# Third group's scores once per pair in four column tiles, and split passes for the queries of later pairs

## The edit

The keys of the third group that a query can see have the query's residue modulo 16. The scores of this group are now computed for all four residues of 4 at once (third_scores), one product per residue of 16: 10 queries of two heads, padded to 32 columns of weights (PLACE), against 64 keys (DEEP). Four such products go to four groups of 32 columns of the array. They are plain float32, and neither keys nor queries of this group are split any more. All score rows take this padded order, 116 of 128 rows used (SROW), so the first two groups' scores have 128 columns of weights; the probability rows are 520 wide and not 712. A transpose puts the rows back in order by a permutation instead of the identity; the third group's 64 probabilities are written twice side by side, so that one transpose serves where two did. A new step masks the third group's scores once per pair. In pairs 1 to 7 the three query blocks are projected in three split passes; the ring of split weights has 4 buffers instead of 3.

```diff
+PLACE, FILLED = 32, 2 * NQD
+SROW = (SUB - 1) * PLACE + FILLED
 NK0 = RES * L0
 KX0, KX1, KX2 = 0, NK0, NK0 + L1
-NKEY = KX2 + NL
+NKEY = KX2 + DEEP
...
-SPLIT = [PER_HP * hp + b for hp in range(HPAIRS) for b in (K2, K1, K0, V0, V1)]
-PER_HP_SPLIT = len(SPLIT) // HPAIRS
-NRAW, NW = 8, 3
+
+FIRST_SPLIT, NEXT_SPLIT = (K2, K1, K0, V0, V1), (K2, Q2, K1, Q1, K0, Q0, V0, V1)
+SPLIT = [PER_HP * hp + b for hp in range(HPAIRS) for b in (NEXT_SPLIT if hp > 0 else FIRST_SPLIT)]
+NRAW, NW = 8, 4
...
-        IN_PARTS = (0, 2)
+        IN_PARTS = (0,)
+        NQPAD = NG + len(IN_PARTS)
         keys, queries = {}, {}
         for g, n in enumerate((NK0, RES * L1, SEQ)):
-            for table, name, shape in ((keys, "keys", [P, n]), (queries, "queries", [P, RES, NROW])):
+            for table, name, shape in ((keys, "keys", [P, n]), (queries, "queries", [P, RES, SUB * PLACE])):
                 table[g] = [m.sb(f"{name}{g}_{part}", shape, F32R) for part in ("hi", "lo")] if g in IN_PARTS else m.sb(f"{name}{g}", shape)
...
-                    for g, at, k in ((0, KX0, slice(0, NK0)), (1, KX1, slice(s * L1, (s + 1) * L1)), (2, KX2, slice(s * NL, (s + 1) * NL))):
-                        c = S_AT + at
-                        out = bank_s[0:NROW, c:c + k.stop - k.start]
-                        if g in IN_PARTS:
-                            last = three_passes(pe, out, [part[:, s, :] for part in queries[g]], [part[:, k] for part in keys[g]])
-                        else:
-                            last = pe.matmul(out, queries[g][:, s, :], keys[g][:, k], start=True, stop=True)
+                    pe.wait_ge(s_qpad, NQPAD)
+                    hi_lo = [part[:, s, :] for part in queries[0]]
+                    three_passes(pe, bank_s[:, S_AT:S_AT + NK0], hi_lo, [part[:] for part in keys[0]])
+                    last = pe.matmul(bank_s[:, S_AT + KX1:S_AT + KX2], queries[1][:, s, :], keys[1][:, s * L1:(s + 1) * L1], start=True, stop=True)
                     last.then_inc(s_sc, 1)
+
+                def third_scores(hp):
+                    pe.wait_ge(s_rot, NKC * (hp + 1))
+                    pe.wait_ge(s_rotq, NG * (hp + 1))
+                    pe.wait_ge(s_qpad, NQPAD)
+                    wait(pe, s_mask3, hp)
+
+                    for s in range(RES):
+                        for j in range(SUB):
+                            rows = slice(j * PLACE, (j + 1) * PLACE)
+                            at = s * NL + j * DEEP
+                            last = pe.matmul(bank_s[rows, HALF + s * DEEP:HALF + (s + 1) * DEEP], queries[2][:, s, rows], keys[2][:, at:at + DEEP],
+                                             start=True, stop=True)
+                    last.then_inc(s_sc3, 1)
 
                 def transpose(hp, s):
                     at, reader = turn_half(hp, ("p", s))
                     pe.wait_ge(s_norm, 4 * hp + s + 1)
+                    if hp == s == 0:
+                        pe.wait_ge(s_order, 3)
                     pe.wait_ge(*reader)
-                    square = keep.ident[0:NROW, 0:NROW]
+                    square = order[0:SROW, :]
+
                     for i in range(NTILE):
                         size = min(P, KX2 - i * P)
-                        pe.transpose(bank_t[0:size, at + i * NROW:at + (i + 1) * NROW], prob[s][:, i * P:i * P + size], square)
-                    for t in range(NPAIR):
-                        i = NTILE + t
-                        last = pe.transpose(bank_t[:, at + i * NROW:at + (i + 1) * NROW], prob[s][:, KX2 + t * P:KX2 + (t + 1) * P], square)
+                        pe.transpose(bank_t[0:size, at + i * NROW:at + i * NROW + SROW], prob[s][0:SROW, i * P:i * P + size], square)
+                    last = pe.transpose(bank_t[:, at + NTILE * NROW:at + NTILE * NROW + SROW], prob_twice[s][0:SROW, :], square)
...
                     project(hp, CV + 1)
+                    third_scores(hp)
                     scores(hp, 0)
...
-                for hp in range(HPAIRS + 1):
-                    now, before = hp < HPAIRS, hp > 0
-                    n = PER_HP_SPLIT * hp
-                    if now and before:
-                        w.lo_part(pool, n + 2)
-                    if now:
-                        for j in range(NKC):
-                            if j == 2:
-                                w.lo_part(pool, n + 3)
-                            if j == 4:
-                                w.lo_part(pool, n + 4)
-                            rotate(hp, j)
-                        for i in range(5, 7):
-                            w.lo_part(pool, n + i)
+                for hp in range(HPAIRS):
+                    n = SPLIT.index(PER_HP * hp)
+                    low = {2: (n + 4, n + 5), 4: (n + 6, n + 7)} if hp > 0 else {2: (3,), 4: (4,)}
+                    if hp > 0:
+                        w.lo_part(pool, n + 3)
+                    for j in range(NKC):
+                        for i in low.get(j, ()):
+                            w.lo_part(pool, i)
+                        rotate(hp, j)
+                    for i in range(3):
+                        w.lo_part(pool, n + len(NEXT_SPLIT if hp > 0 else FIRST_SPLIT) + i)
...
+                def mask_third(hp):
+                    dve.wait_ge(s_sc3, hp + 1)
+                    wait(dve, s_tr, 4 * hp)
+                    to = cols(prob[0], KX2, (RES, NKEY + P), (DEEP, 1))
+                    source = bank_s[:, HALF:HALF + RES * DEEP].rearrange("p (s n) -> p s n", s=RES)
+                    dve.tensor_tensor(to, source, keep.mask12[:, L1:].unsqueeze(1).broadcast_to([P, RES, DEEP]), ALU.add).then_inc(s_mask3, 1)
+
                 def mask_and_max(hp, s):
                     n = 4 * hp + s
                     dve.wait_ge(s_sc, n + 1)
                     wait(dve, s_tr, n - 3)
-                    dve.tensor_tensor(prob[s][:, 0:KX1], bank_s[0:NROW, S_AT:S_AT + KX1], keep.mask0[:, (RES - 1 - s) * L0:(2 * RES - 1 - s) * L0], ALU.add)
-                    dve.tensor_tensor(prob[s][:, KX1:NKEY], bank_s[0:NROW, S_AT + KX1:S_AT + NKEY], keep.mask12[:], ALU.add).then_inc(s_mask, 1)
+                    dve.tensor_tensor(prob[s][:, 0:KX1], bank_s[:, S_AT:S_AT + KX1], keep.mask0[:, (RES - 1 - s) * L0:(2 * RES - 1 - s) * L0], ALU.add)
+                    dve.tensor_tensor(prob[s][:, KX1:KX2], bank_s[:, S_AT + KX1:S_AT + KX2], keep.mask12[:, 0:L1], ALU.add).then_inc(s_mask, 1)
                     dve.wait_ge(s_mask, n + 1)
+                    dve.wait_ge(s_mask3, hp + 1)
...
-                    dve.tensor_scalar(prob[s][:], prob[s][:], den[s][:], None, ALU.mult).then_inc(s_norm, 1)
+                    dve.tensor_scalar(prob[s][:, 0:KX2], prob[s][:, 0:KX2], den[s][:], None, ALU.mult)
+                    dve.tensor_scalar(prob_twice[s].rearrange("p (a n) -> p a n", a=2), prob[s][:, KX2:NKEY].unsqueeze(1).broadcast_to([P, 2, DEEP]),
+                                      den[s][:], None, ALU.mult).then_inc(s_norm, 1)
```

More of the change, by code:

```diff
@@ L50 @@
 AT0, AT1, ATQ = NL - L0, NL - L1, NL - NQL
+SUB = 4
+DEEP = NL // SUB
+NQD = NQL // SUB
 NROW = 2 * NQL
+PLACE, FILLED = 32, 2 * NQD
+SROW = (SUB - 1) * PLACE + FILLED
 NK0 = RES * L0
 KX0, KX1, KX2 = 0, NK0, NK0 + L1
-NKEY = KX2 + NL
+NKEY = KX2 + DEEP
 S_AT = HALF - KX2
@@ L67 @@
 PTW = NTILE * NROW
-SUB = 4
-DEEP = NL // SUB
 NPAIR = SUB // 2
-NQD = NQL // SUB
 NPL = NPAIR * RES
@@ L248, in attention @@
     NKC = len(KEY_CHUNKS)
-    IN_PART_CHUNKS = [c for c in KEY_CHUNKS if CHUNKS[c][1] != 1]
+    IN_PART_CHUNKS = [c for c in KEY_CHUNKS if CHUNKS[c][1] == 0]
     NKHI = len(IN_PART_CHUNKS)
-    QSTEPS = 5
+    QSTEPS = 4
     NVC, NVCOPY = 1 + RES, 3
@@ L260, in attention @@
         XSLOTS = 5
-        places = m.sb("x_or_values_and_prob", [P, max(XSLOTS * SEQ + RES * P + NL, NVT * P + RES * NKEY + 2 * PTW)])
+        places = m.sb("x_or_values_and_prob", [P, max(XSLOTS * SEQ + RES * P + NL, NVT * P + RES * (NKEY + P) + 2 * PTW)])
         x = [places[:, k * SEQ:(k + 1) * SEQ] for k in range(XSLOTS)]
         values = places[:, 0:NVT * P].rearrange("p (t n) -> p t n", n=P)
-        at_prob, at_probT = NVT * P, NVT * P + RES * NKEY
-        prob = [places[0:NROW, at_prob + s * NKEY:at_prob + (s + 1) * NKEY] for s in range(RES)]
+        at_prob, at_probT = NVT * P, NVT * P + RES * (NKEY + P)
+        prob = [places[:, at_prob + s * (NKEY + P):at_prob + s * (NKEY + P) + NKEY] for s in range(RES)]
+        prob_twice = [places[:, at_prob + s * (NKEY + P) + NKEY:at_prob + (s + 1) * (NKEY + P)] for s in range(RES)]
         probT = places[:, at_probT:at_probT + 2 * PTW].rearrange("p (t n) -> p t n", t=2)
@@ L288, in attention @@
         zsil = m.sb("silu_z", [P, HPAIRS, NQ])
-        top = [m.sb(f"top{s}", [NROW, 1]) for s in range(RES)]
-        bias = [m.sb(f"bias{s}", [NROW, 1]) for s in range(RES)]
-        den = [m.sb(f"den{s}", [NROW, 1]) for s in range(RES)]
+        top = [m.sb(f"top{s}", [P, 1]) for s in range(RES)]
+        bias = [m.sb(f"bias{s}", [P, 1]) for s in range(RES)]
```

(86 more changed lines are left out.)

2 lines of the change are left out of this document (removed).

## The computation

```
WIN_DIL = ((128, 1), (512, 4), (2048, 16))          # three groups of (window, dilation)
h = _rmsnorm(x, pre_norm_g)
proj = h @ w_in                                     # q, k, v of 3 groups x 16 heads x 64, and z
q = _apply_rope(qkv[:, :, 0], cos, sin); k = _apply_rope(qkv[:, :, 1], cos, sin)
for g, (window, dilation) in enumerate(WIN_DIL):    # query t attends to t - j*dilation, j = 0..window/dilation
    o_g, lse_g = _dilated_window_attention(q[:, :, g], k[:, :, g], v[:, :, g], dilation, window // dilation)
o = sum of softmax(lse)[g] * o_g                    # one softmax over the keys of all three groups
y = (o * silu(z)) @ w_out;  x = x + _rmsnorm(y);  x = x + (p @ w_proj) * sigmoid(x @ w_gate)
# the second layer is a gated convolution of 31 taps between projections
```

## Baseline

| | before |
|---|---|
| time, median of 2 runs | 639.76 us (639.49 to 640.04) |
| time of the profiled execution | 640.16 us |
| its span, slowest core | 638.4 us (cores 624.5 to 638.4) |
| TensorE busy, products / weight loads | 613.0 us (96%) / 576.1 us (90%) |
| VectorE busy | 390.8 us (61%) |
| ScalarE busy | 272.9 us (43%) |
| GpSimd busy | 246.7 us (39%) |
| low part of one weight block, GpSimd | 2382 ns, 39 of them |
| high part of one weight block, ScalarE | 1052 ns, 40 of them |

### Profiler output for the unedited kernel

The page is one execution under the profiler, slowest core; times in us unless marked ns, Lnnn a source line. Parts: engine busy times, 40 slices in busy tenths (PEclk is TensorE's granted clock), DMA queues, the critical chain, the costliest instruction groups (busy, mean ns, idle before and its releaser), DMA issues. The chain is left out here.

```text
span 638.4 us, 12220 instructions; the slowest of 8 cores (624.5 to 638.4 us)
## 1 busy us (share of the span) xinstructions
PE 613.0 (96%) x4652; PEld 576.1 (90%) x4652; DVE 390.8 (61%) x928; ACT 272.9 (43%) x683; POOL 246.7 (39%) x245
## 2 busy tenths in 40 slices
PE   2999999999999999999999999999999899999988
PEld 2589999999999999999999989998889898999988
DVE  4666387388388488488488488454551526995332
ACT  5743206306306406406406406247540534885431
POOL 4548245365366256256256256000000102993010
PEclk9999799999999999999999999999999998888878
DMA  8936013313413313413313413364669684667541
GB/s 252 318 104 172 27 56 93 117 45 104 117 40 108 119 41 103 123 38 104 124 38 100 128 33 104 97 174 138 217 214 299 202 249 121 216 191 230 179 134 33
DMA packets 24777, 84.63 MB, mean 133 GB/s; under 512 B 3056, under 2 KB 4752, under 8 KB 24592
## 3 DMA queue, kind: packets, MB, share of 16 engines
q1 hardware_dynamic: 24384, 83.73, 43.1%
q10 hardware_dynamic: 336, 0.13, 0.1%
HBM read 83.33 MB, written 0.52 MB: 131 GB/s over the span
## 5 line engine op out<-in xcount | busy, mean ns | idle before, releaser
L145 PE MATMUL all_bank_p<-layer_h_hi,all_w_hi 128*128 128x336 f32 (+2 forms) x480 | 167.1, 348 | 11.7 <-DVE layer_h_lo L1044 11.7
L146 PE MATMUL all_bank_p<-layer_h_lo,all_w_hi 128*128 128x336 f32 (+2 forms) x480 | 160.8, 335 | 0.0
L147 PE MATMUL all_bank_p<-layer_h_hi,all_w_lo 128*128 128x336 f32 (+2 forms) x480 | 160.8, 335 | 0.0
L193 POOL TENSOR_TENSOR all_w_lo<-all_w_raw,all_w_hi 128x1024 fp32r<-128x1024 f32 x39 | 92.9, 2382 | 115.8 <-ACT all_w_hi L187 115.8
L145 PEld LDWEIGHTS all_bank_p<-layer_h_hi,all_w_hi 128*128 128x128 f32 x480 | 91.4, 190 | 20.0 <-issue 14.2
L147 PEld LDWEIGHTS all_bank_p<-layer_h_hi,all_w_lo 128*128 128x128 f32 x480 | 91.3, 190 | 6.2
L146 PEld LDWEIGHTS all_bank_p<-layer_h_lo,all_w_hi 128*128 128x128 f32 x480 | 91.6, 191 | 5.2
L767 ACT ACTIVATE at_x_or_values_and_prob<-at_x_or_values_and_prob,at_bias 80x712 f32<-80x712 f32 x32 | 28.5, 891 | 144.1 <-DVE at_bias L1002 144.1
L951 DVE TENSOR_TENSOR at_rope_parts_or_mixed<-all_bank_p,all_sin 64x160 f32<-64x160 f32 (+3 forms) x120 | 69.5, 579 | 1.6
L948 DVE TENSOR_TENSOR at_rope_parts_or_mixed<-all_bank_p,all_cos 128x512 f32<-128x512 f32 (+2 forms) x37 | 27.4, 740 | 45.4 <-PE all_bank_p L147 40.1
L493 PE MATMUL all_bank_p<-all_h_queries,all_w_raw 128*128 128x160 f32 x368 | 54.4, 301 | 0.0
(11 more groups left out here) (248 smaller groups left out, 1185.4 us busy)
## 6 DMA issues: line engine op xcount, KB each, us to landing
all_w_raw<-w SPq DMA_DIRECT2D x136, 512.0 KB, 4.9
all_w_raw<-xt SPq DMA_DIRECT2D x8, 512.0 KB, 4.2
at_x_or_values_and_prob<-xk SPq DMA_DIRECT2D x5, 512.0 KB, 9.1
ta_pp_weights<-pw SPq DMA_DIRECT2D x1, 1024.0 KB, 9.0
all_h_queries<-xq SPq DMA_DIRECT2D x1, 640.0 KB, 10.5
all_cos<-xk SPq DMA_DIRECT2D x1, 512.0 KB, 12.0
all_sin<-xk SPq DMA_DIRECT2D x1, 512.0 KB, 13.9
at_deep_prob<-xk SPq DMA_DIRECT2D x1, 512.0 KB, 14.7
```

The costliest lines, as they stand in the source:

```text
L145: pe.matmul(out, lhs[0], rhs[0], start=first, stop=False)
L146: pe.matmul(out, lhs[0], rhs[1], start=False, stop=False)
L147: return pe.matmul(out, lhs[1], rhs[0], start=False, stop=last)
L193: eng.tensor_tensor(self.lo[n % NW][:], self.raw[SPLIT[n] % NRAW][:], f(self.hi[n % NW][:]), ALU.subtract).then_inc(self.s_lo, 1)
```

## Timing with the edit

The kernel needs nearly the same time, 0.47% less.

The kernel took 637.31 us (median of 13 runs, 635.18 to 646.4), the kernel before 640.04 us (median of 12, 638.86 to 641.51 and one of 712.73); the ratio is 0.9953, with a 95% interval of 0.9935 to 0.9971. The profiled execution took 637.31 us. This number cannot be read without the cores' clocks: in most executions of the kernel before, and in few of this one, some cores had a granted TensorE clock of 0.81 through the last 100 us and ended about 12 us later.

What follows compares the result with a forecast made beforehand. TensorE was taken to bound the eight pairs of heads. The sum 639.8 - 5.5 (scores) - 1.5 (transposes) + 6.5 (queries) gave about 639 us, taken as 636 for partly hidden loads, range 616 to 650.

Steps and rivals of the forecast that it cites:

- TensorE's instructions set the time of the pairs: Eight pairs of heads: TensorE, busy for 96% of the span, bounds them; instruction changes there move the end almost one for one.
- The query blocks: Query projections, 21 blocks: 24 split passes limited by weight loads take 2.64 us against 2.22, net plus 0.3 us, 6.5 in all.
- a change of number type that goes: Query blocks: a change of type disappears, taking 0.1 us off each block.
- the loads are partly hidden: Split query passes: if weight loads are partly hidden, as the transposes' are, time falls from 639, to 621 with streaming alone.
- The third group's scores: Pairs' scores: twelve split passes go (1.38 us), sixteen float32 products come (0.7 us); saves 0.7 us a pair, 5.5 in eight.
- The transposes: Transposes of each residue: one fewer, at 116 columns instead of 80, saves 1 to 2 us in all.
- Slack of the other engines: Engines beside TensorE have slack; POOL gains three low parts of 2.38 us a pair, loses two thirds of third-group key rotation.
- The strongest rival: Query blocks: a short split pass takes 278 ns, 4.5 us more a block, kernel some 725 us; slower overall had chance 0.15.

## Afterwards

### Why the prediction was right, and where it was not

The time forecast was 636 us within 616 to 650, and it was 637.3. That the number came so close is luck, since two large errors cancel: the work was forecast to get 4 us shorter and got 7 us longer, and a better clock behind the pairs of heads, which the sum did not have, gave about 10 us back. What did hold is that TensorE's instructions set the time of the pairs: on one core at full clock the part behind them began 7.3 us later.

**The main cause.** The work became 7 us longer and the clock of the last part better. In executions in which all cores kept their clock the kernel before took 629.4 us (median of three) and the kernel after 636.4 us. But in 34 of 37 executions of the kernel before, one to three pairs of neighbouring cores had a mean granted clock of 0.96, which in the profiled executions is 0.81 through the last 100 us, steadily between TensorE's two levels of 1.2 and 2.4 GHz. Such a core ended at 636.8 us where the others ended at 625.2, and so the kernel took 639 to 640 us. The kernel after had such a pair in 4 of 15. What was lost in the pairs of heads came back, and 3 us more, in a part of the kernel that the change doesn't touch. By stretch, on a low and a full core of the kernel before (last numbers: granted clock, share and rate of DMA):

```profile
core 3: us, PE busy (x) PEld busy (x) DVE busy (x) ACT busy (x) POOL busy (x), PEclk, DMA share, GB/s
250.00:430.00 180.00, 178.65 (x1350) 170.05 (x1349) 118.41 (x268) 70.21 (x199) 74.84 (x52) 1.00 0.32 97
520.00:530.00 10.00, 7.51 (x52) 7.11 (x51) 4.66 (x12) 5.54 (x14) 0.00 (x0) 0.94 0.58 167
530.00:540.00 10.00, 10.00 (x67) 10.00 (x67) 5.46 (x21) 3.02 (x11) 1.39 (x4) 0.89 0.41 118
540.00:580.00 40.00, 40.00 (x260) 40.00 (x259) 38.54 (x150) 35.53 (x104) 36.19 (x87) 0.81 0.68 207
...
core 0: us, PE busy (x) PEld busy (x) DVE busy (x) ACT busy (x) POOL busy (x), PEclk, DMA share, GB/s
530.00:540.00 10.00, 10.00 (x75) 10.00 (x74) 6.48 (x25) 4.77 (x15) 3.20 (x8) 0.99 0.50 160
540.00:580.00 40.00, 37.15 (x288) 36.39 (x287) 38.03 (x148) 34.66 (x104) 35.83 (x86) 1.00 0.75 231
```

The last two rows are core 0 in the same execution: same program, clock 1.00, and 288 products from 540 to 580 us where core 3 does 260. Core 3 was fully busy in the ten microseconds before its clock settled at 0.81, but so was core 0. In the kernel after, core 7:

```profile
540.00:580.00 40.00, 39.23 (x295) 38.64 (x294) 35.70 (x138) 32.08 (x96) 32.22 (x77) 1.00 0.73 223
```

The Trainium skill's page "TensorE: Matmul & The Clock Gate" (section "Seeing it yourself") states a peak-current limiter that takes a die to 13/16 of the clock once three of its cores run dense matmuls. The level agrees, 0.8125 against 0.81 here. The unit does not: here cores 2 and 3 were low beside cores 0 and 1 of the same die at full clock. Nor does the moment: from 250 to 430 us, when all eight cores were in the dense pairs, core 3 was busy for 178.65 of 180 us at 1.00. The measurement decides.

**The query blocks: right mechanism, size too small.** The prediction held that a split pass of 160 columns is set by loading its 128 columns of weights and not by its moving side. It was 112 ns a pass against 110 ns forecast from float32 instructions with one moving column (two of them make a product), and with half of the weight columns loaded it fell to 75 ns. By the Trainium skill ("TensorE: Matmul & The Clock Gate", section "LDWEIGHTS (loading the stationary operand)") a load takes its number of columns divided by 1.2 in nanoseconds; for 128 columns that makes 107 ns, an estimate near the measured 112. The transposes below do not follow it: with 128 columns of weights they start 70 to 100 ns apart. But the term was put at 0.3 us a block, 6.5 us in all, and was 0.54 us (2.76 against 2.22), 11.3 us over 21 blocks. The forecast took off 0.1 us for a change of number type that goes; it doesn't go, since float32 transposes still stand beside these blocks, and the first pass after them starts 0.16 us before its second. The forecast was then lowered from the sum's 639 to 636 us in case the loads are partly hidden; at 112 ns a pass they were not. With only the split queries added to the kernel before, a core ended at 634.8 us, 9.6 us later; with only the new scores, at 620.9 us.

**The third group's scores: right.** Four column tiles overlap. A pair's third group took 0.59 us (0.7 forecast) and a residue's other scores 0.72 us where all of its scores had taken 1.04, so a pair saves 4 x 0.32 - 0.59 = 0.69 us, 5.5 us in eight pairs, as forecast. Within it two small misses cancel: the four residues' scores got 1.28 us shorter a pair and not 1.38, and the new product for the third group took 0.59 us and not 0.7.

**The transposes: wrong sign.** The prediction saw one of six go and took 1 to 2 us off. Six of 80 columns took 0.40 us and five of 116 took 0.44; per transpose 0.067 and 0.087 us. The 32 sets measured cost 1.2 us more. The step that failed left the price of one transpose about the same while its moving side grew from 80 to 116 columns. The kernel before:

```profile
252.76 0.44 PE L528 MATMUL all_bank_t<-all_ident,at_x_or_values_and_prob 80*128 80x80 f32 x4
253.04 0.30 PE L531 MATMUL all_bank_t<-all_ident,at_x_or_values_and_prob 80*128 80x80 f32 x2
```

and the kernel after:

```profile
242.50 0.56 PE L562 MATMUL all_bank_t<-at_rows_in_order,at_x_or_values_and_prob 116*128 116x116 f32 x4
242.90 0.26 PE L563 MATMUL all_bank_t<-at_rows_in_order,at_x_or_values_and_prob 116*128 116x116 f32 x1
```

Four transposes lie between 252.76 and 253.04, 0.07 us each, and four between 242.50 and 242.90, 0.10 us each, although their weights have up to 128 columns in both. The price grew with the moving side and with the rows of the weights, which are as many; no run separates the two.

**Slack of the other engines: wrong.** "The other engines have slack" was read from busy shares. In the kernel after TensorE waited for VectorE before the first group's keys, 1.4 us in seven waits on one core, and the value products with these waits took 1.8 us longer; with only the split queries or only the new scores added there was no such wait. With half-width loads in the query blocks, which freed 18 us of TensorE's time (21 blocks of 2.76 against 1.88 us), TensorE's waits rose to 12.7 us.

**The strongest rival** was that a short split pass takes as long as a float32 product, 278 ns, and the kernel 725 us. It did not happen: 112 ns.

**What stays open** is why the old pairs bring 0.81 to the last part. It does not hang on the query passes: with them alone added, 9 of 11 executions were low (had such a pair), and with the new scores alone 1 of 5. Kernels with the old scores and no added waits inside the pairs were low in 47 of 52 (before, split queries alone, one long wait after the pairs); those with the new scores in 5 of 20. With a wait of about 1.1 us in every pair none of eight executions had it (in two more, four cores ran at 0.82 to 0.85 over their whole span), and with one wait of 11.9 us after the pairs all four had it. It does not hang on when the last part begins: on core 0 at 435.23 us in the kernel before, at 432.60 with the new scores alone, and at 448.07 with the long wait. Cutting the old third group to one pass left it in 4 of 6. A load over the whole pair stage that the new scores lower is one guess, but the split passes, which stretch that stage by 10 us, hardly changed it; no run isolates the cause.

### What to carry to other kernels

Compare kernels core by core at equal granted clock before crediting a change: here the median fell by 3 us while the work grew by 7 us, and the better half alone (new scores, float32 queries) took 624.6 us (median of five, one of them 635.2). Splitting a float32 product into three passes did not pay where the moving side is short: with 128 columns of weights, 160 moving columns cost 2.76 us a block against 2.22, although with 64 columns of weights the same 24 passes take 1.88 us. And when TensorE is 96% busy, the engine behind it may still be only a few microseconds from the end: read the waits that appear once work is taken away.

### What the runs showed of the hardware that was not expected

- The clock of 0.81 came in pairs of neighbouring cores, never for cores 0 and 1 in 37 executions of the kernel before, and in the profiled one it lasted from about 540 us to the end.
- VectorE's multiplication of 456 columns by the inverse denominator took 0.46 us alone and 1.40 us beside GpSimd. Timelines of VectorE and of GpSimd, kernel after:

```profile
270.21 0.46 DVE L1067 TENSOR_SCALAR at_x_or_values_and_prob<-at_x_or_values_and_prob,at_den 128x456 f32<-128x456 f32 x1
...
281.61 1.40 DVE L1067 TENSOR_SCALAR at_x_or_values_and_prob<-at_x_or_values_and_prob,at_den 128x456 f32<-128x456 f32 x1
```

```profile
281.45 1.29 POOL L939 TENSOR_TENSOR at_keys<-at_rope_parts_or_mixed 128x512 f32<-128x512 f32 x1 [3.46 <-DVE at_rope_parts_or_mixed L995]
```

  GpSimd's addition ran from 281.45 to 282.74, and VectorE's work ended 0.3 us behind it. The Trainium skill's page "SBUF — State Buffer" (section "Who interferes with whom") has GpSimd and a VectorE instruction that uses both ports, which a tensor_scalar like this one can, exclude each other: the one that comes second waits for the first's whole instruction, and the trace agrees. With 21 more low parts of weights on GpSimd such meetings became the rule: the median of this instruction is 1.39 us for 456 columns, and 0.46 us with the new scores alone; for the 712 columns of the old scores it was 0.59 us before and 1.52 us with the split queries alone.
- 32 float32 instructions of 64 moving columns in four column tiles took 0.58 us, 18 ns each.
